# Projection-tail weights in two-chunk transfers over paired buffers

## The edit

From the first chunk of `out` on, a transfer brings two chunks of `ORDER` into two neighbouring buffers. 14 pairs hold them: five of the ring, four of the late buffers, and those over the convolution, the keys, `b`, the skip and the frames. Of the two rows of 4 KB that a partition gets, both come from neighbouring rows of the 256, so that it reads 8 KB in one piece; partition `j` then holds rows `2j` and `2j + 1`. The transposes of the activations take every second column to fit that. A pair that is loaded waits for the uses of both of its buffers, and the pair over the frames also for the head outputs `Y1`. The skip pair, once two buffers that joined one by one, is used only from the change's own stage on.

```diff
-          "probs", "skip1", "skip0")
+          "probs", "skip0", "skip1")
+PAIRED_FROM = SEQ_OF["out", 0]
+PAIRS = [b for b in range(0, RING - 1, 2)] + [RING + b for b in range(0, LATE, 2)] + [
+    RING + LATE + SPARES.index(n) for n in ("conv0", "keys0", "b0", "skip0", "frames0")]
...
-    free, waiting, out = list(range(RING)), joins(), []
+    free, waiting, out = list(range(RING)), sorted(joins(), key=lambda j: j[1]), []
...
-    for s in range(len(ORDER)):
+    for s in range(PAIRED_FROM):
...
+    joined, until_now = dict(joins()), {b: s for s, b in enumerate(out)}
+    ready = {b: max(until_now.get(b, -1), until_now.get(b + 1, -1), joined.get(b, -1), joined.get(b + 1, -1))
+             for b in PAIRS}
+    ready[RING + LATE + SPARES.index("frames0")] = SEQ_OF["ssm", 4]
+    for s in range(PAIRED_FROM, len(ORDER), 2):
+        b = min(PAIRS, key=lambda b: (ready[b], b))
+        out += [b, b + 1]
+        ready[b] = s + 1
...
         def wait_raw(engine, name):
             s = SEQ_OF[name]
-            engine.wait_ge(raw_loaded[BUFFER_OF[s]], 16 * LOADS_OF[s])
+            engine.wait_ge(raw_loaded[BUFFER_OF[TRANSFER_OF[s]]], 16 * SIGNALS_OF[s])
...
-                buffer = BUFFER_OF[s]
-                if LOADS_OF[s] > 1:
-                    sp.wait_ge(chunk_used, s - BUFFER_OF[s - 1::-1].index(buffer))
...
+                if TRANSFER_OF[s] < s:
+                    continue
+                for r in range(s, s + 1 + (s >= PAIRED_FROM)):
+                    buffer = BUFFER_OF[r]
+                    if r >= PAIRED_FROM and buffer == RING + LATE + SPARES.index("frames0"):
+                        wait_bank(sp, "M", "Y1")
+                    if LOADS_OF[r] > 1:
+                        sp.wait_ge(chunk_used, max(q for q in range(s) if BUFFER_OF[q] == buffer) + 1)
...
                 src, i = PLACE[name]
-                sp.dma_start(chunk(s), (wcore, wall)[src][i]).then_inc(raw_loaded[buffer], 16)
+                if s < PAIRED_FROM:
+                    sp.dma_start(chunk(s), (wcore, wall)[src][i]).then_inc(raw_loaded[BUFFER_OF[s]], 16)
+                else:
+                    two = wall[i:i + 2].rearrange("a p c -> (a p) c").rearrange("(j q) c -> j (q c)", q=2)
+                    sp.dma_start(chunk_pair(s), two).then_inc(raw_loaded[BUFFER_OF[s]], 16)
...
-            def turn_rows(job, rows):
+            def turn_rows(job, rows, paired=False):
                 out = opened("R", job)
                 for j in range(4):
-                    mm = pe.transpose(out[:, j * P:(j + 1) * P], rows[:, j * P:(j + 1) * P], ident)
+                    c = slice(j // 2 * 2 * P + j % 2, (j // 2 + 1) * 2 * P, 2) if paired else slice(j * P, (j + 1) * P)
+                    mm = pe.transpose(out[:, j * P:(j + 1) * P], rows[:, c], ident)
...
-            turn_rows("mix", mix_tm)
+            turn_rows("mix", mix_tm, True)
...
-            turn_rows("h", h_tm)
+            turn_rows("h", h_tm, True)
...
-                        turn_rows(f"ff{s}", ff_tm[:, s % 2, :])
+                        turn_rows(f"ff{s}", ff_tm[:, s % 2, :], True)
```

More of the change, by code:

```diff
@@ L97, in joins @@
     last = SEQ_OF[f"x{SLOTS - 1}", 0]
-    out = [(RING + LATE + i, SEQ_OF[at[n]] if n in at else last) for i, n in enumerate(SPARES)]
+    out = [(RING + LATE + i, SEQ_OF[at[n]] if n in at else last + 1) for i, n in enumerate(SPARES)]
     return out + [(RING + i, last + (i >= LATE_SPLIT)) for i in range(LATE)]
 def buffers():
-    free, waiting, out = list(range(RING)), joins(), []
+    free, waiting, out = list(range(RING)), sorted(joins(), key=lambda j: j[1]), []
     until = {RING + LATE + i: DECAY_UNTIL if n[:5] == "decay" else FRAMES_UNTIL
              for i, n in enumerate(SPARES) if n[:5] in ("decay", "frame")}
-    for s in range(len(ORDER)):
+    for s in range(PAIRED_FROM):
         if waiting and s >= waiting[0][1] + len(free):
@@ L114, in buffers @@
         free.append(out[-1])
+    joined, until_now = dict(joins()), {b: s for s, b in enumerate(out)}
[6 more added lines that the diff above has]
+        ready[b] = s + 1
     return out
 BUFFER_OF = buffers()
-LAST_IN = {b: s for s, b in enumerate(BUFFER_OF)}
+LAST_IN = {b: s for s, b in enumerate(BUFFER_OF[:PAIRED_FROM])}
 LOADS_OF = [BUFFER_OF[:s + 1].count(BUFFER_OF[s]) for s in range(len(ORDER))]
+TRANSFER_OF = [s - (s >= PAIRED_FROM and (s - PAIRED_FROM) % 2) for s in range(len(ORDER))]
+SIGNALS_OF = [sum(BUFFER_OF[r] == BUFFER_OF[TRANSFER_OF[s]] and TRANSFER_OF[r] == r for r in range(s + 1))
+              for s in range(len(ORDER))]
 SLOT_STEPS = {2: ["rope_tr"], 3: ["n0_tr", "ck0_tr"], 4: ["n1_tr", "ck1_tr"], 5: ["C_tr"], 6: ["uk_tr0", "uk_tr1"],
@@ L401, in core_program @@
                                   decay_c[:, 0, :], decay_c[:, 1, :], probs_c[:],
-                                  skip_c[:, 1, :], skip_c[:, 0, :])))
+                                  skip_c[:, 0, :], skip_c[:, 1, :])))
         spare_lo = dict(zip(SPARES, (frames_l[:, 0, :], frames_l[:, 1, :], query_l[:], conv_l[:, 0, :], conv_l[:, 1, :], keys_l[:, 0, :], keys_l[:, 1, :],
@@ L405, in core_program @@
                                      decay_l[:, 0, :], decay_l[:, 1, :], probs_l[:],
-                                     skip_l[:, 1, :], skip_l[:, 0, :])))
+                                     skip_l[:, 0, :], skip_l[:, 1, :])))
         banks = {p: [ctx.enter_context(nc.psum_tensor(f"ps_{p}{i}", [P, N], F32)) for i in range(2)] for p in "ATRM"}
@@ L486, in chunk, with chunk_pair @@
             return wlate[:, buffer - RING, :] if buffer < RING + LATE else spare[SPARES[buffer - RING - LATE]]
+        def chunk_pair(s):
+            buffer = BUFFER_OF[s]
+            if buffer < RING:
+                tile = wraw[:, buffer:buffer + 2, :]
+            elif buffer < RING + LATE:
+                tile = wlate[:, buffer - RING:buffer - RING + 2, :]
+            else:
+                tile = {"conv0": conv_c, "keys0": keys_c, "b0": b_c, "skip0": skip_c, "frames0": frames_c}[
+                    SPARES[buffer - RING - LATE]][:]
+            return tile.rearrange("p a c -> p (a c)")
         def low(s):
@@ L534, in _ @@
                     sp.wait_ge(x_in[0], 16)
-                buffer = BUFFER_OF[s]
-                if LOADS_OF[s] > 1:
-                    sp.wait_ge(chunk_used, s - BUFFER_OF[s - 1::-1].index(buffer))
[L539 to L548, removed]
-                src, i = PLACE[name]
-                sp.dma_start(chunk(s), (wcore, wall)[src][i]).then_inc(raw_loaded[buffer], 16)
+                if TRANSFER_OF[s] < s:
[6 more added lines that the diff above has]
+                        sp.wait_ge(chunk_used, max(q for q in range(s) if BUFFER_OF[q] == buffer) + 1)
+                    elif buffer == RING:
+                        sp.wait_ge(chunk_used, SEQ_OF[SPLIT[-1], 0] + 1)
+                    elif buffer == RING + LATE_SPLIT:
+                        sp.wait_ge(xp_saved, SLOTS)
+                        sp.wait_ge(silu_done, SLOTS)
+                        wait_bank(sp, "R", f"x{SLOTS - 1}")
+                    elif buffer >= RING + LATE:
+                        spare_free(SPARES[buffer - RING - LATE])
+                src, i = PLACE[name]
+                if s < PAIRED_FROM:
+                    sp.dma_start(chunk(s), (wcore, wall)[src][i]).then_inc(raw_loaded[BUFFER_OF[s]], 16)
+                else:
+                    two = wall[i:i + 2].rearrange("a p c -> (a p) c").rearrange("(j q) c -> j (q c)", q=2)
+                    sp.dma_start(chunk_pair(s), two).then_inc(raw_loaded[BUFFER_OF[s]], 16)
                 if s == 2:
```

## The computation

```python
D_MODEL = 1024; SEQ = 256; DEC_SEQ = 32; D_FF = 4 * D_MODEL
# earlier: input projection, convolution, SSD scan -> y_ssm; latent attention -> y_mla
mix = (g_ssm * y_ssm + g_mla * y_mla) @ lp['w_out']           # 1024 x 1024
h = _layernorm(ALPHA * x + mix, lp['ln1_g'], lp['ln1_b'])
ff = jnp.square(jax.nn.relu(h @ lp['w_up'])) @ lp['w_down']   # 1024 x 4096, 4096 x 1024
y = _layernorm(ALPHA * h + ff, lp['ln2_g'], lp['ln2_b'])
```

## Where the time went without the edit

| | us |
|---|---|
| median of 3 runs | 371.82 |
| range of the runs | 368.84 to 372.14 |
| the profiled execution, its own time | 368.37 |
| its span on the slowest core (5) | 366.5 |
| spans of the 8 cores | 363.3 to 366.5 |

### One profiled run, no edit

How to read it: one execution, slowest core, us unless ns; L and a number is a source line. 1 busy time by engine, 2 the same in 40 slices (tenths; PEclk the granted TensorE clock), 3 DMA queues, 4 the chain that set the end, 5 groups by cost and what they waited for, 6 DMA issues and landing times.

```text
span 366.5 us, 5401 instructions; the slowest of 8 cores (363.3 to 366.5 us)
## 1 busy us (share of the span) xinstructions
PE 330.6 (90%) x2134; PEld 194.1 (53%) x2134; DVE 156.2 (43%) x296; ACT 115.8 (32%) x254; POOL 31.4 (9%) x77
## 2 busy tenths in 40 slices
PE   0797999999999999999999999985999599999873
PEld 0757767765776657565379857662433233333211
DVE  2327677539652545425134499993110211011002
ACT  3216865254334219233234535623100100000001
POOL 0051003012111104000000011100000000000000
PEclk9998999999999999699999999996999789999998
DMA  7999999999999999999999969999999999999991
GB/s 228 322 330 316 316 299 284 308 322 337 340 343 313 324 336 342 337 325 328 312 331 340 299 232 289 322 338 344 335 317 316 335 329 350 316 333 339 343 329 43
DMA packets 32186, 114.92 MB, mean 314 GB/s; under 512 B 3808, under 2 KB 4208, under 8 KB 31904
## 3 DMA queue, kind: packets, MB, share of 16 engines
q1 hardware_dynamic: 30240, 108.11, 90.0%
q0 software_dynamic: 960, 4.10, 3.5%
q10 hardware_dynamic: 960, 2.36, 2.1%
HBM read 113.27 MB, written 1.29 MB: 313 GB/s over the span
## 4 chain that ended last, share of the span: by engine, by line
PE 79%; DMA 10%; DVE 4%; ACT 4%; SPq 1%; issue 1%; DVEq 0%
PE ps_T L595 31%; PE ps_A L581 8%; PE ps_A L584 7%; PE ps_A L587 7%; DMA query_c<-in_wall 5%; PE ps_A L595 4%; PE ps_R L603 3%; DMA wraw<-in_wall 3%; PE ps_M L682 2%; PE ps_M L667 2%; PE ps_M L738 2%; PE ps_T L763 2%; DMA x<-in_xT 2%; PE ps_M L705 1%; PE ps_R L617 1%
## 5 line engine op out<-in xcount | busy, mean ns | idle before, releaser
L1298 DVE SCALAR_TENSOR_TENSOR cv<-xp,vec,cv 128x292 f32<-128x292 f32 x72 | 37.6, 522 | 31.6 <-ACT cv L1079 29.9
L581 PE MATMUL ps_A<-xh,whi 128*128 128x288 f32 x224 | 38.8, 318 | 11.0 <-ACT xh L1025 11.0
L581 PEld LDWEIGHTS ps_A<-xh,whi 128*128 128x128 f32 x224 | 32.3, 198 | 29.5 <-issue 17.6
L1233 DVE TENSOR_TENSOR wlo<-wraw,whi 128x1024 fp32r<-128x1024 f32 x20 | 24.5, 1223 | 49.9 <-ACT whi L1010 49.8
L1010 ACT CAST whi<-wraw 128x1024 fp32r<-128x1024 f32 x20 | 20.9, 1046 | 50.6 <-DMA wraw<-in_wcore 36.5
L584 PE MATMUL ps_A<-xl,whi 128*128 128x288 f32 x224 | 35.4, 302 | 0.0
L584 PEld LDWEIGHTS ps_A<-xl,whi 128*128 128x128 f32 x224 | 32.4, 195 | 0.0
L595 PE MATMUL ps_T<-wraw,xown 128*64 128x512 f32 x116 | 28.3, 612 | 0.0
L587 PE MATMUL ps_A<-xh,wlo 128*128 128x288 f32 x160 | 24.7, 296 | 0.0
L1658 POOL COPY cnew<-xp 128x6 f32<-128x6 f32 x24 | 12.3, 513 | 137.1 <-ACT xp L1074 137.1
L587 PEld LDWEIGHTS ps_A<-xh,wlo 128*128 128x128 f32 x160 | 22.6, 190 | 0.0
(11 more groups left out here) (390 smaller groups left out, 505.7 us busy)
## 6 DMA issues: line engine op xcount, KB each, us to landing
wraw<-in_wall SPq DMA_DIRECT2D x73, 512.0 KB, 14.4
wraw<-in_wcore SPq DMA_DIRECT2D x44, 512.0 KB, 10.7
wlate<-in_wall SPq DMA_DIRECT2D x22, 512.0 KB, 16.1
keys_c<-in_wall SPq DMA_DIRECT2D x12, 512.0 KB, 12.2
conv_c<-in_wcore SPq DMA_DIRECT2D x6, 512.0 KB, 11.9
conv_c<-in_wall SPq DMA_DIRECT2D x6, 512.0 KB, 14.0
b_c<-in_wall SPq DMA_DIRECT2D x6, 512.0 KB, 17.1
frames_c<-in_wall SPq DMA_DIRECT2D x5, 512.0 KB, 11.4
```

Source lines behind the costliest of these rows:

```text
L581: pe.matmul(out, whi[:, h, column[k]], xh[:, k, :], start=k == 0, stop=False)
L1233: tt(low(s), chunk(s), whi[:, n % HI_RING, :].bitcast(F32), ALU.subtract).then_inc(split_lo, 1)
L1298: stt(cv[:, u, :], xp[:, u, 1 + tap:1 + tap + CW], v1(V_CONVW + tap * SB + b), cv[:, u, :], ALU.mult, ALU.add).then_inc(tap_chain if tap < ...
```

## A guess before measuring

The prediction took the weight stream to bound the kernel where the change acts. From 371.8 us it took 2.3 for the rate and added 0.5 for a gap: 370.0 us, 8 times in 10 between 364.5 and 373.5.

## Measured

About level: a run takes 0.44% more time than it did.

The kernel became 0.44% slower: 371.71 us against 370.56 us, medians of 20 runs each, ratio 1.0044 with a 95% interval of 1.0030 to 1.0059. Here that is 1.6 us slower, where I had put the likeliest case 1.8 us faster. The profiled execution took 370.94 us with a span of 369.1 us on its slowest core (3), against 366.5 us before.

What follows compares the result with a forecast made beforehand.

Steps and rivals of the forecast that it cites:

- What binds: Where the change acts, the weight stream was said to bind, with DMA engines busy 0.99 to 1.00 at 322 to 344 GB/s.
- The gain of a larger transfer: Over out, up and down, the longer piece was to raise the rate 1 to 3%, 2% likeliest, or 2.3 us.
- The gap near the head outputs: A short gap in the weight stream near the head outputs, counted at 0.5 us lost.
- The strongest way to the other side: Around head outputs and first norm, queue dry about 5 us, no rate gain: 376.8 us; slower by over 1% had 0.13.
- 28 buffers for 30: In the weight queue, fewer buffers and waits for both halves of a pair should still leave the engines fed.
- The last pair: At the end of the stream, fetching the final two chunks as one pair was to cost nothing visible.

## Afterwards

### Why the prediction was wrong

The direction was wrong: 1.8 us faster was forecast as likeliest, 0.44% or 1.6 us slower was measured, inside the stated range but clear of no change. The main cause is a gap in the weight stream from 256 to 268 us, which the pairing of the buffers opened: by itself it made the kernel 0.89% or 3.3 us slower. A chunk is 512 KB of weights here.

**What binds: right.** The forecast had the stream of weights bind the tail. The DMA engines are full from 300 to 340 us in every kernel, and the end follows the last landing.

**The gain of a larger transfer: right.** It was put at 2% of the rate, 2.3 us. With the pairs and waits kept and each pair fetched by two ordinary transfers of 512 KB, the cores drew 334.6 GB/s from 280 to 352 us. With transfers of 1 MB in pieces of 8 KB they drew 341.4, or 2.0% more. The gain is not even: from 300 to 340 us it was 343.6 for 333.4, or 3.1%, and from 280 to 300 us nothing, 335.2 in both. The last landing came 1.4 us earlier, 359.5 for 360.9 in the mean of the cores. In the time the large transfers brought 1.0089 down to 1.0044 of the kernel before, about 1.7 us, and that is net of 0.9 us that they cost at the end. So the gain was between 1.4 and 2.6 us. Whether the longer piece or the larger transfer makes it, no run shows.
The Trainium skill, in HBM Reference, Specifications (TRN2), gives about 358 GB/s a core; the 343.6 here lie under it. In DMA: Bandwidth & Descriptors, under Bandwidth, Measured, the Trainium skill advises transfers of at least 1 MiB; the rate here rose with them, and the kernel's time does not follow it, since a larger transfer also needs a larger free place.

**The gap near the head outputs: the step that failed.** It was counted at 0.5 us, because the last transfer of the kernel before had been in flight for 19.29 us and the queue so looked deep. That depth is the depth at the end. In the stretch where PE finishes the heads and frees no weight buffer for some time, the stream lives on what has been issued before. The pairing could not use the buffers without a free neighbour, so SyncE had issued ten chunks of `out` and `up` at the stop and not 14, and its longest wait for a used chunk grew from 4.6 to 8.3 us. The cores' rate from 256 to 268 us fell from 337.9 to 277.2 GB/s: 60.7 GB/s over 12 us are 0.73 MB, or 2.2 us of stream. With the pairs and waits of the change but transfers as before, the kernel took 1.0089 of the kernel before (1.0063 to 1.0116), 3.3 us more, and the last landing came 2.8 us later. With the same transfers and the first 20 chunks of the stretch in the single buffers that the kernel before gives them, it took 0.9988 (0.9967 to 1.0009), and the landing was back within 0.2 us. The strongest way to the other side in the prediction was this one, a queue that runs dry around the head outputs, at 5 us and with no gain in rate; the mechanism was named and its weight in the sum was too small.

**28 buffers for 30: rightly called cheap.** The kernel at 0.9988 used 28, and waited for both halves of every pair, in the last 52 chunks.

**The last pair: missed.** It was said to cost nothing visible. The four matmul records behind the last landing of the kernel before were read as two chunks, though four records are one. So the kernel before had one chunk left there, 1.10 us; the changed one had two, 1.96 us. With the last pair fetched in two transfers the kernel took 1.0015 of the kernel before and not 1.0044; the intervals, 0.9992 to 1.0037 and 1.0030 to 1.0059, overlap, so the 0.9 us rest on the trace.

**The sum with measured terms.** 3.3 us for the pairing at the head outputs, where 0.5 had been put, and 0.9 us at the end, where nothing had, stand against a gain of 2.6 us, where 2.3 had been put: 1.6 us slower. The 2.6 us are what is left between measured times, so this sum comes out by construction; the traces, with the landing 1.4 us earlier in the mean of the cores, show only a part of them.

**What stays open.** A kernel that starts the pairs only at the fifth chunk of the second quarter of `up`, 20 chunks on, should have kept the rate and closed the gap, and I expected 0.993 to 0.997; it took 1.0051. Two costs are known. The 20 chunks ahead of it came as halves with a piece of 4 KB at every 8 KB, and that layout alone, for all 72 chunks of the kernel before, cost 1.37% or 5.1 us, so 20 of them may cost 1.4 us (an estimate, in proportion). The second chunk at the end costs 0.9 us. The two make 2.3 us, over the measured 1.9, and leave only 0.4 us of gain for 26 large transfers at 342.5 GB/s. The 1.4 us are not seen in its stream, though: from 228 to 352 us it moved more than the kernel before, 333.2 GB/s for 331.5. Where the rest of its gain went was not settled; the traces show only that its engines ran out unevenly, at a share of 0.46 from 354 to 356 us where it was 0.75 before, with the last landing as late as before. Why the interleaved pieces make a kernel slower was not found either.

### What to carry to other kernels

Read the depth of a prefetch queue in the stretch where the consumer stands still, by the chunks issued before the stop, and not at the end: pairs that left four chunks fewer there cost 3.3 us here. A larger transfer is worth its rate only if its place comes free as early as the small ones' did, so pair where pairs are free and keep single buffers, contiguous in the source too, through a stall. Keep the last transfers small, since the end waits for a whole one: that was worth 0.9 us in the trace, and 1.0 to 1.1 us in times whose intervals overlap.

### What the runs showed of the hardware that I had not expected

- At the same bytes, with all 8 cores streaming and all DMA engines full, transfers of 1 MB with 8 KB a partition in one piece drew 341.4 GB/s a core from 280 to 352 us, and transfers of 512 KB with 4 KB drew 334.6. Within that the gain ran from nothing (280 to 300 us) to 3.1% (300 to 340 us).
- Pieces of the same 4 KB taken at every 8 KB of the source, each row of a pair in a transfer of its own, made the kernel 1.37% slower than whole contiguous chunks, 0.4 us of it by the strided transposes. With the engines full there were stretches of 309, 317 and 318 GB/s for 337, 338 and 333, but also one of 337 for 316.
- The DMA engines of a core do not finish a deep queue together. In the interleaved kernel the mean share of core 1's engines went 0.87, 0.60, 0.33, 0.16 in steps of 2 us from 356 us on, and its last transfer landed at 366.5 us; in the kernel before it went 0.54, 0.02, with the landing at 358.8 us.
